# Moving the second half's input norm, the last stage's first loads and one set of weight sums in a decoder block on eight cores

## What was changed

`norm_u(1, kk)` moves from row blocks 2 to 9 of the first half's down product to row blocks 1, 2, 4, 6, 7, 9, 11 and 12, and the load of its rows to behind the store of a row block. The second half's first weight sums move from row block 14 to 15. In the plain blocks (the first six), the weight sums for the next block stand ahead of the evacuation. GpSimd issues the `w_down` load ahead of the sum of squares, and the first two raw weight blocks of the second half at row block 12 and not 11. In the second half, `wp[0]`, `wpp` and `pTb` are loaded at row blocks 4, 7 and 10 and not ahead of row block 0. `wp[1]` and the first four `h3` loads start when the last row block is half done, and not after it.

```diff
--- before.py
+++ after.py
@@ -1269,12 +1269,15 @@
                 w.wait_ge(s_sil, 4 * gi + sil_no)
                 dve.tensor_tensor(out=aT[:, f, t * 512:t * 512 + 512], in0=x, in1=set_of(gi // 22, blk)[0][c], op=ALU.mult).then_inc(s_a, 1)
 
+            KN = {1: 0, 2: 1, 4: 2, 6: 3, 7: 4, 9: 5, 11: 6, 12: 7}
             KK = {0: (0, 1), 1: (2,), 2: (3, 4), 3: (5,), 4: (6, 7), 5: ()}
             for hf in range(2):
                 for blk in range(NBLK):
                     gi, sb, up = hf * 22 + blk // 2, sb_of(hf, blk), blk % 2
                     sl, ut, sn = set_of(hf, blk)
                     B = [ps[4 * up + i] for i in range(4)]
+                    if blk + 1 < NBLK and not std(hf, blk + 1):
+                        weight_sums(hf, blk + 1)
                     if std(hf, blk):
                         for c in range(4):
                             r = rall[:, c % 2 * 512:c % 2 * 512 + 512]
@@ -1287,9 +1290,6 @@
                                 product(blk, gi, c, o, c + 1)
                         for kk in KK[blk]:
                             norm_u(0, kk)
-                    if blk + 1 < NBLK and not std(hf, blk + 1):
-                        weight_sums(hf, blk + 1)
-                    if std(hf, blk):
                         continue
                     d11, d22 = ut if up else (sl[0], sl[3])
                     s3, s4, s1 = sn[sb % 2]
@@ -1331,9 +1331,9 @@
                         o = h1[n % 3][:, t * 512:t * 512 + 512]
                         w.wait_ge(s_dn, 2 * di + t + 1)
                         dve.tensor_tensor(out=o, in0=ps[bb[t]], in1=o, op=ALU.add).then_inc(s_h1, 1)
-                    if hf == 0 and 2 <= n < 10:
-                        norm_u(1, n - 2)
-                    if hf == 0 and n == 14:
+                    if hf == 0 and n in KN:
+                        norm_u(1, KN[n])
+                    if hf == 0 and n == 15:
                         weight_sums(1, 0)
                     if n == 15:
                         w.wait_ge(s_esq, di + 1)
@@ -1484,16 +1484,21 @@
                     pool.tensor_tensor(out=s1, in0=s1, in1=s3, op=ALU.add).then_inc(s_s34, 1)
                 block_done(hf, NBLK - 1)
                 load_wd(2)
-                if hf == 1:
-                    pool.dma_start(out=wp[0], in_=w_pg[0]).then_inc(d_wp[0], 16)
-                    pool.dma_start(out=wpp, in_=w_pp_v).then_inc(d_pp, 16)
-                    pool.dma_start(out=pTb, in_=pT_v).then_inc(d_pp, 16)
                 for n in range(16):
                     di = hf * 16 + n
                     if 2 * n + 3 < 32:
                         w.wait_ge(s_wdh, di + 1)
                         load_wd(2 * n + 3)
-                    if hf == 0 and n == 11:
+                    if hf == 1 and n == 4:
+                        pool.dma_start(out=wp[0], in_=w_pg[0]).then_inc(d_wp[0], 16)
+                    if hf == 1 and n == 7:
+                        pool.dma_start(out=wpp, in_=w_pp_v).then_inc(d_pp, 16)
+                    if hf == 1 and n == 10:
+                        pool.dma_start(out=pTb, in_=pT_v).then_inc(d_pp, 16)
+                    if 2 * n + 4 < 32:
+                        w.wait_ge(s_dn, 2 * di + 2)
+                        load_wd(2 * n + 4)
+                    if hf == 0 and n == 12:
                         w.wait_ge(s_uc, 16)
                         load_raw(1, 0)
                         load_raw(1, 1)
@@ -1501,12 +1506,8 @@
                         w.wait_ge(s_esq, di + 1)
                         w.wait_ge(s_eacc, hf * 14 + n - 1)
                         pool.tensor_tensor(out=acc2, in0=acc2, in1=sqE, op=ALU.add).then_inc(s_eacc, 1)
-                    if 2 * n + 4 < 32:
-                        w.wait_ge(s_dn, 2 * di + 2)
-                        load_wd(2 * n + 4)
-            w.wait_ge(s_dn, 64)
+            w.wait_ge(s_wdh, 32)
             pool.dma_start(out=wp[1], in_=w_pg[1]).then_inc(d_wp[1], 16)
-            w.wait_ge(s_dn, 64)
             for i, (n, hf) in enumerate(order):
                 if i % 8 == 0:
                     for q in range(2):
@@ -1618,6 +1619,13 @@
                 if kk == 1:
                     w.wait_ge(s_rs, 8)
                     sp.dma_start(out=r1buf, in_=rall[:, HT:S]).then_inc(d_r1, 16)
+            def load_h3(i):
+                n, hf = order[i]
+                w.wait_ge(d_h1s[n % 3], 16 * (hf * H1C[n % 3] + n // 3 + 1))
+                if hf == 0:
+                    w.wait_ge(d_h1s[n % 3], 16 * H1C[n % 3])
+                sp.dma_start(out=h3[i % 5], in_=hbuf[n * 128:(n + 1) * 128, hf * HT:(hf + 1) * HT]).then_inc(d_h3[i % 5], 16)
+
             for hf in range(2):
                 def load_h1(n):
                     sp.dma_start(out=h1[n % 3], in_=hbuf[n * 128:(n + 1) * 128, hf * HT:(hf + 1) * HT]).then_inc(d_h1[n % 3], 16)
@@ -1643,14 +1651,21 @@
                             w.wait_ge(d_h1s[(n + 1) % 3], 16 * (hf * H1C[(n + 1) % 3] + (n + 1) // 3))
                             w.wait_ge(s_esq, di - 1)
                         load_h1(n + 1)
-                    if hf == 0 and n < 8:
-                        w.wait_ge(s_un, 32 + 4 * n)
-                        load_hr(1, n)
+                    if hf == 0 and n == 0:
+                        load_hr(1, 0)
                     if hf == 0:
                         w.wait_ge(s_v, n + 1)
                         sp.dma_start(out=vbuf[n * 128:(n + 1) * 128, :], in_=us[n % 2]).then_inc(d_us[n % 2], 16)
                     w.wait_ge(s_h1, 2 * di + 2)
                     sp.dma_start(out=hbuf[n * 128:(n + 1) * 128, hf * HT:(hf + 1) * HT], in_=h1[n % 3]).then_inc(d_h1s[n % 3], 16)
+                    if hf == 0 and n in (1, 2, 4, 6, 7, 9, 11):
+                        kk = (1, 2, 4, 6, 7, 9, 11).index(n) + 1
+                        w.wait_ge(s_un, 32 + 4 * kk)
+                        load_hr(1, kk)
+                    if hf == 1 and n == 14:
+                        w.wait_ge(s_wdh, 32)
+                        for i in range(4):
+                            load_h3(i)
                 if hf == 0:
                     w.wait_ge(s_eaccv, 1)
                     sp.dma_start(out=accbuf, in_=acc2).then_inc(d_acc, 16)
@@ -1660,15 +1675,6 @@
             for gk in range(4):
                 sp.dma_start(out=u0p[:, gk * 4:(gk + 1) * 4, :], in_=vbv[:, gk * 4:(gk + 1) * 4, :]).then_inc(d_v, 16)
 
-            def load_h3(i):
-                n, hf = order[i]
-                w.wait_ge(d_h1s[n % 3], 16 * (hf * H1C[n % 3] + n // 3 + 1))
-                if hf == 0:
-                    w.wait_ge(d_h1s[n % 3], 16 * H1C[n % 3])
-                sp.dma_start(out=h3[i % 5], in_=hbuf[n * 128:(n + 1) * 128, hf * HT:(hf + 1) * HT]).then_inc(d_h3[i % 5], 16)
-
-            for i in range(4):
-                load_h3(i)
             for i, (n, hf) in enumerate(order):
                 if i + 4 < 32:
                     w.wait_ge(s_out, 2 * i)
```

## The computation

```python
D_MODEL, BATCH, SEQ, PLE_DIM = 2048, 8, 2048, 256
D_FF = 5632

def rms_norm(x, g):
    x32 = x.astype(jnp.float32)
    y = x32 * lax.rsqrt(jnp.mean(x32 * x32, axis=-1, keepdims=True) + EPS)
    return (y * g.astype(jnp.float32)).astype(x.dtype)

def reference(x, p, ...):
    ...
    h = h + jnp.concatenate([ya, yd], axis=-1) @ w_out[i]
    u2 = rms_norm(h, g_ffn[i])
    h = h + (jax.nn.silu(u2 @ w_gate[i]) * (u2 @ w_up[i])) @ w_down[i]
    gate = jax.nn.sigmoid(rms_norm(h, g_ple[i]) @ w_ple_gate[i])
    h = h + gate * rms_norm(p[i] @ w_ple_proj[i], g_ple_out[i])
    return h
```

## Baseline

| | before |
|---|---|
| median of three timed runs | 3252.74 us |
| profiled execution, own time | 3254.61 us |
| its span, slowest core | 3252.8 us |
| spans of the eight cores | 3225.5 to 3252.8 us |
| TensorE matmul busy | 3041.0 us (93%) |
| VectorE, ScalarE, GpSimd busy | 1572.7, 1063.2, 741.8 us |
| granted TensorE clock, mean of the slowest core | 0.984 |
| down products (line 828), first to last matmul | 1791.9 to 2973.1 us |
| `w_down` loads, issue to landing (median) | 8.1 us |

### One profiled run, no edit

One profiled execution on the slowest core, in us unless ns is written; L12 is line 12 of the kernel. 1 busy time (PEld: TensorE's weight loads), 2 busy tenths in 40 slices (PEclk: granted clock), 3 DMA queues, 4 the chain that ended last, 5 costly groups with the idle time before them and its releaser, 6 DMA issues.

```text
span 3252.8 us, 49057 instructions; the slowest of 8 cores (3225.5 to 3252.8 us)
## 1 busy us (share of the span) xinstructions
PE 3041.0 (93%) x16529; PEld 1508.9 (46%) x16844; DVE 1572.7 (48%) x2631; ACT 1063.2 (33%) x1904; POOL 741.8 (23%) x660
## 2 busy tenths in 40 slices
PE   5889899999989999999999989999999998999898
PEld 2445555555554444444444434444444443444343
DVE  7677655555553115666665132166666530001554
ACT  4676666666664222122222011122222210112111
POOL 4412211111111330122222111122222221110333
PEclk8999999999999999999999999999999998999999
DMA  8322111110333788454444667755655566666762
GB/s 213 90 52 47 29 30 26 22 34 7 70 110 94 196 198 195 86 91 89 82 89 83 148 164 188 153 99 87 90 87 85 89 113 143 136 132 145 200 166 100
DMA packets 86370, 346.25 MB, mean 106 GB/s; under 512 B 9104, under 2 KB 17552, under 8 KB 70128
## 3 DMA queue, kind: packets, MB, share of 16 engines
q0 software_dynamic: 28768, 177.68, 32.6%
q1 hardware_dynamic: 57360, 165.42, 16.3%
HBM read 455.72 MB, written 64.49 MB: 160 GB/s over the span
## 4 chain that ended last, share of the span: by engine, by line
PE 77%; DVE 7%; DMA 7%; issue 4%; ACT 3%; SPq 1%; POOL 1%; DVEq 0%; ACTq 0%; another core or an unknown queue 0%; POOLq 0%
PE psall L786 30%; PE psall L828 13%; PE psall L734 7%; PE psall L600 6%; PE psall L848 6%; DMA arena<-hbuf 3%; PE psall L684 3%; PE psall L666 3%; PE psall L766 3%; PE psall L620 2%; DMA arena<-w_down 2%; DMA arena<-xT 1%; DVE arena L1089 1%; PE psall L866 1%; ACT arena L915 1%
## 5 line engine op out<-in xcount | busy, mean ns | idle before, releaser
L786 PE MATMUL psall<-arena 128*128 128x512 bf16 x4500 | 989.6, 380 | 11.7 <-DVE arena L1244 6.2
L786 PEld LDWEIGHTS psall<-arena 128*128 128x128 bf16 x4592 | 449.9, 98 | 551.2 <-issue 11.6
L828 PE MATMUL psall<-arena 128*128 128x512 bf16 x2760 | 614.2, 382 | 35.0 <-DMA arena<-w_down 32.1
L600 PE MATMUL psall<-arena 128*128 128x512 bf16 x1534 | 460.9, 384 | 12.1 <-DVE arena L1089 8.5
L828 PEld LDWEIGHTS psall<-arena 128*128 128x128 bf16 x2816 | 276.8, 98 | 372.0 <-issue 46.2
L937 ACT ACTIVATE arena<-psall 128x512 bf16<-128x512 f32 (+3 forms) x640 | 316.0, 533 | 183.1 <-PE psall L666 142.9
L982 ACT ACTIVATE arena<-psall 128x512 f32<-128x512 f32 x246 | 146.7, 597 | 673.0 <-PE psall L786 669.4
L1333 DVE TENSOR_TENSOR arena<-psall,arena 128x512 f32<-128x512 f32 x64 | 41.2, 686 | 541.6 <-PE psall L828 440.5
L684 PE MATMUL psall<-arena 128*128 128x129 bf16 x2176 | 226.1, 221 | 25.6 <-DVE arena L1156 22.8
L1393 POOL TENSOR_TENSOR arena<-arena 128x512 bf16<-128x512 f32 x100 | 118.3, 1183 | 554.1 <-DVE arena L1096 386.5
L848 PE MATMUL psall<-arena 128*128 128x512 bf16 x1004 | 227.3, 382 | 13.6 <-DVE arena L1349 12.5
(11 more groups left out here) (162 smaller groups left out, 3194.9 us busy)
## 6 DMA issues: line engine op xcount, KB each, us to landing
arena<-hbuf SPq DMA_DIRECT2D x96, 512.0 KB, 7.0
arena<-w_gate POOLq DMA_DIRECT2D x44, 1024.0 KB, 9.6
arena<-w_up POOLq DMA_DIRECT2D x44, 1024.0 KB, 9.7
arena<-w_down POOLq DMA_DIRECT2D x64, 704.0 KB, 8.1
hbuf<-arena SPq DMA_DIRECT2D x64, 512.0 KB, 5.4
arena<-w_in POOLq DMA_DIRECT2D x17, 1024.0 KB, 8.3
arena<-xT SPq DMA_DIRECT2D x16, 1024.0 KB, 9.3
arena<-xT SPq DMA_DIRECT2D x32, 512.0 KB, 7.0
```

The lines of the kernel that those rows point to most:

```text
L600: mm = pe.matmul(ps[b], lhsT=wB[wi % 3][:, k, c0:c0 + 128], rhs=uT[:, k, tc * 512:tc * 512 + 512], start=k == 0, stop=k == 15)
L786: mm = pe.matmul(ps[bank], lhsT=weights[:, k0 + k, c0:c0 + 128], rhs=u[:, k, :], start=first and k == 0, stop=done and k == 7, skip_group_ ...
L828: mm = pe.matmul(ps[bb[t]], lhsT=wd[q % 3][:, f % 22, :], rhs=aT[:, f, t * 512:t * 512 + 512], start=f == 0, stop=f == NF - 1)
```

## Measured

New time over old: 0.9865, so faster.

| | before | changed |
|---|---|---|
| median of the undisturbed timed runs (three of five each) | 3252.74 us | 3209.72 us |
| median of all five timed runs | 3259.32 us | 3213.91 us |
| profiled execution's span, slowest core | 3252.8 us (core 6) | 3206.2 us (core 2) |
| spans of the eight cores | 3225.5 to 3252.8 us | 3189.9 to 3206.2 us |
| TensorE matmul busy, slowest core | 3041.0 us (93%) | 3028.9 us (94%) |

The ratio of the changed kernel to the kernel before is 0.9865, 95% interval [0.9841, 0.9888]: about 44 us of 3253. Some executions ran disturbed, with a lower clock on one die or both; the ratios and the times of the experiments leave them out, and one experiment is left with a single execution and no ratio.

The account below looks back on a forecast made before the run. The prediction took TensorE to set the time, so that its idling counts. Its terms, 20 + 18 + 10 + 6 - 5 = 49 us, taken from 3252.7 us gave 3204 us, range 3186 to 3230.

Parts of the forecast that it names:

- First half, about 20 us back: First half's down product: spread norms and w_down issued ahead of the sum return about 20 of 23.6 us lost.
- exposed weight sums: Second half's start: first weight sums run after the last row block, behind two additions; TensorE idles about 5 us.
- Second half, about 18 us: Second down product: three weight loads stood ahead of one w_down chunk; put between later chunks, about 18 us return.
- The strongest way to end slower: Down products: three late weight loads and the raw pair each hold up a w_down chunk by 16.1 us; 3306 us.
- Last stage, about 10 us, because the residual rows load earlier: Start of last stage: TensorE waits 12.5 us on the gate scaling; loading the output sum's residual earlier wins about 10.
- Weight sums ahead of the evacuation, 6 us: Line 1244, before the seven-product blocks: weight sums ahead of the evacuation remove a 6.2 us TensorE wait, counted as 6.

## Review

### Why the prediction was right, and where it was not

The forecast was 3204 us (3186 to 3230), 49 us of gain; measured were 3209.72 us (3213.91 as the median of all five runs) and a ratio of 0.9865 [0.9841, 0.9888], about 44 us. The main cause is that TensorE no longer waits for down-product weights: these waits fell from 32.1 to 3.8 us on the slowest core, and the two down products became 9.2 and 16.7 us shorter as means of the cores, 26 of the 41 us that the stages lost in all.

- **First half, about 20 us back, 5 of them given away to exposed weight sums.** The mechanism was right: the norms held SyncE's list, the residual rows came late, VectorE slipped, the sum of squares slipped with it, and the weight load behind that sum came late. With the load put back behind the sum the down product took 2.7 us more, with the norms and their loads put back 0.7 us (no more than such means scatter), with both 19.0 us; so either part of the change suffices, and their gains do not add. The net was smaller than the 15 us forecast: 9.2 us as a mean, 11.6 us from the slowest core before to the slowest after (325.8 to 314.2). What is left on that core is a wait of 3.8 us for a chunk asked for behind the pair of raw weights issued at row block 12 (that the pair delays it is read from the order of the list; no run moved it back), the 4.5 us for which the weight sums are exposed (5 were forecast), and about 2 us more (314.2 less 303.9, 3.8 and 4.5), most of it lower clock: from 2063 to 2068 us, behind the first of these waits, the granted clock was 0.67 and 17 matmuls ran, in the next 5 us 24. No kernel ran with the weight sums left at row block 14, so whether those 4.5 us had to be given away is open. The loss of all cores was also smaller than that of the core the prediction read: 321.5 us as a mean against 325.8.
- **Second half, about 18 us.** Right in cause and size: 16.7 us as a mean, 19.1 on the slowest core (323.0 to 303.9). With the three weight loads alone put back ahead of the product, it took 322.0 us in place of 303.9 and the kernel 3231.07 us. The loads cost nothing at row blocks 4, 7 and 10.
- **The strongest way to end slower**, that the moved loads each hold up a chunk by 16.1 us, did not come: the three late loads cause no wait, the raw pair one of 2.1 to 3.8 us.
- **Last stage, about 10 us, because the residual rows load earlier.** This step failed. The wait did hang on the late residual rows: GpSimd's output sum waited 41.0 us for them, and the gate scaling and TensorE behind it. But loading them earlier was not what mended it. With the residual rows late again and the early weight blocks kept, the stage took 251.8 us; with the rows early and the weight blocks late it took 258.8 (262.1 before). With both early it took 255.3 us in the changed kernel and 252.2 to 253.9 in four other executions with the same last stage, so beside the early weights the early rows won nothing and cost 0.4 to 3.5 us. The prediction overlooked that the change also starts three weight blocks about 9 us ahead of the product's end; in the kernel before they were asked for as the stage began, together with the 4 MB of u0p (the first half's rows), which then landed a median of 26.3 to 29.8 us after issue, against 17.9 to 21.9 with the weights alone early. Early residual rows beside early weights push u0p back again, to 21.5 to 29.3 us, and TensorE waits up to 7.8 us for it. With two of the weight blocks held back until u0p was through, all eight cores took 251.0 to 251.1 us.
- **Weight sums ahead of the evacuation, 6 us.** Mis-sized: 6.4 us went with the wait, and 2.7 us more in the stage behind it (462.0 to 459.3), because in the kernel before the granted clock fell with the wait. No run undid this part alone; that the order did it is read from VectorE's timeline, where the sums start at 1326.36 us, behind the evacuation (line 1284), in the kernel before (core 6), and at 1320.42 us, ahead of it (line 1287), in the changed one (core 2):

```profile
1324.89 0.68 DVE L1284 TENSOR_TENSOR arena<-psall,arena 128x512 f32<-128x512 f32 x1
...
1326.36 1.22 DVE L1240 TENSOR_TENSOR arena<-arena 128x2048 bf16<-128x2048 bf16 x1
```

```profile
1320.42 1.22 DVE L1240 TENSOR_TENSOR arena<-arena 128x2048 bf16<-128x2048 bf16 x1
...
1323.36 0.69 DVE L1287 TENSOR_TENSOR arena<-psall,arena 128x512 f32<-128x512 f32 x1
```

The wait is not gone for good: on 3 of the 56 cores of the seven experiments it came back, with 1.1, 2.3 and 8.3 us; the last of them where VectorE had waited 4.9 us for a row of `h` ahead of the sums. The windows of the kernel before on core 6, the wait in the first:

```profile
1320.00:1330.00 10.00, 3.78 (x18) 1.51 (x17) 8.75 (x13) 0.00 (x0) 0.53 (x1) 0.94 0.48 84
1330.00:1340.00 10.00, 9.95 (x34) 3.97 (x34) 3.00 (x5) 2.03 (x4) 1.26 (x1) 0.72 0.10 20
1340.00:1350.00 10.00, 9.95 (x47) 4.53 (x47) 4.91 (x7) 3.19 (x6) 2.68 (x3) 1.00 0.34 53
...
1332.00:1335.00 3.00, 3.00 (x9) 1.06 (x7) 0.32 (x1) 0.60 (x1) 0.00 (x0) 0.50 0.00 0
```

After 6.2 us of idling, TensorE does 34 matmuls in 10 us in which it does not wait, and 47 in the next 10. The 13 that are missing, at 0.2158 us, are 2.8 us, about what the stage lost. The granted clock of 0.72 is a mean of a stretch at the lower level, 1.2 GHz (0.50 from 1332 to 1335 us), and one at 2.4 GHz. The Trainium skill has these two levels too ("TensorE: Matmul & The Clock Gate", Part 1: the idle array is gated to half its clock, and activity releases it). The trace agrees, with 0.50 behind the wait and 1.00 in the last of the 10 us windows.

Part of the near hit is luck. On the slowest cores, which the prediction read, the terms came out as 11.6 us (first half, 15 forecast), 19.1 (second half, 18), 7.9 (last stage, 10) and 9.1 (the weight sums with their clock, 6), and the second half's blocks took 0.7 us more: misses both ways nearly cancel, and the 10 us of the last stage came for the most part from another cause than the one named.

### What to carry to other kernels

When a load is late, look at what stands ahead of it in its list before looking at the load: a w_down chunk behind three loads not yet needed cost 18 us, the same three loads between later chunks nothing. When a change starts several loads earlier, the one that mended a wait need not be the one that the wait named: undo them one at a time, since here the early start of the named one, the residual rows, won nothing beside that of the weights. And two parts that each cut the same chain do not add: either one alone was worth nearly all of the 19 us.

### What the runs showed of the hardware

- A wait of TensorE can cost more than its length: 2.7 us more behind one of 6.2 us in the kernel before, at a granted clock of 0.72 over the next 10 us. Behind the 4.5 us wait for the exposed weight sums the granted clock was 0.51 from 2097 to 2100 us (changed kernel, core 2).
- Loads of two queues hold each other up although neither waits for the other. The u0p loads (SyncE's queue) landed a median of 12.8 to 19.7 us after issue on the eight cores with two weight blocks on GpSimd's queue held back, and 21.5 to 29.3 us without that. The Trainium skill has this rule ("DMA: Bandwidth & Descriptors", Issuing engines are not separate DMA queues: loads started by ScalarE, SyncE or GpSimd end up on the same 16 DMA engines and interleave). The trace agrees, by those medians.
